# The first group norm's mean, from rounded parts in four 512-column matmuls

### What is the reference?

```python
def _normalize(x):
    mu = jnp.mean(xf, axis=-1, keepdims=True)
    var = jnp.mean(jnp.square(xf - mu), axis=-1, keepdims=True)
    return (xf - mu) * lax.rsqrt(var + LN_EPS)

def _conformer_conv_branch(a, a_gate, z, conv_w, conv_b, gn_g, gn_b):
    h = a * jax.nn.sigmoid(a_gate)
    h = lax.conv_general_dilated(h, ...31 taps, one channel each...) + conv_b
    hn = _normalize(h.reshape(b_, s_, B_GROUPS, E_B // B_GROUPS)).reshape(b_, s_, E_B)
    hn = hn * gn_g + gn_b
    return jax.nn.silu(hn) * jax.nn.silu(z)
```

### What was edited?

The first half's convolved tiles are rounded by ScalarE (`mean_hi`, behind the drain of the second `za` unit) and the rest is taken by VectorE (`mean_lo`, one unit later) into the upper half of `b_parts`, which is free between the mask weights of the start and the parts of `y_a`. `conv_mean(0)` multiplies each part with the matrix of 1/128, 512 columns at a time. The second half stays as it was. Three semaphores of the start are joined in one to make room for the new ones.

```diff
--- before.py
+++ after.py
@@ -218,6 +218,7 @@
         reg_w = sb("reg_w", [P, UW])
         wsT = reg_w[:, 0:1024].rearrange("p (g i) -> p g i", g=KD)
         gn_sq = reg_w[:, 0:1024].rearrange("p (t s) -> p t s", t=NT)
+        mean_parts = b_parts[:, 4:8, :, :]
         wsT_hi, wsT_lo = b_hi[:, 4:8, :], b_lo[:, 4:8, :]
         bs_bc = reg_w[:, 1024:2048].rearrange("p (g i) -> p g i", g=KD)
         va = reg_w[:, 0:1024].rearrange("p (r n) -> p r n", r=NR)
@@ -242,6 +243,7 @@
         vec = vectors[:, 0:120]
         w_conv = vectors[:, 120:120 + TAPS * KD]
         vec2 = vectors[:, 120 + TAPS * KD:]
+        o128_r = o128[:, :].bitcast(F32R)
         fm = sb("fm", [P, KD])
         r_bc = sb("r_bc", [P, S])
         r8_bc = sb("r8_bc", [P, S])
@@ -293,8 +295,8 @@
         names = """loaded0 loaded1 loaded2 wi_T wi_ready x_loaded0 x_loaded1 vec_loaded vec2_loaded early_loaded
             late_loaded consts hi_ready lo_ready multiplied act_drained dve_drained vchain achain
             ssq_ready inv_ready root_ready scale_ready second_hi numbers half_lo xr_ready first_loaded first_hi first_lo in_hi
-            in_lo xr_T xT_loaded pT_hi pT_lo wsT_sb wsT_hi wsT_lo rowsum_mm bs_ready
-            h_ready tap parts_copied parts_added conv_mean d_ready gsq_ready gvar_ready gstd_ready grcp_ready gbc_ready
+            in_lo xr_T xT_loaded pT_hi wsT_sb wsT_hi early_lo rowsum_mm bs_ready
+            h_ready tap parts_copied parts_added conv_mean d_ready mean_hi mean_lo gsq_ready gvar_ready gstd_ready grcp_ready gbc_ready
             hn_ready silu_ready yb_ready stats_v vn_ready mixed y_a ya_hi
             ya_lo yb_hi yb_lo mg_hi mg_lo x1_hi x1_lo gate_sig
             b2_hi b2_lo rb_ready rcol_ready gfree dots
@@ -304,7 +306,7 @@
             yc_lo m2_hi m2_lo x4_hi x4_lo r4_ssq r4_ready sq_up h_hi h_lo fin_y
             fin_ssq fin_inv fin_std fin_out fin_act fin_g fin_bias fin_part most_mm stored bias_reloaded0 bias_reloaded1 mg_added km_step
             mx_ready up_summed x3_ready u_gated sel_ready branch_half m2_T out_half x1_rows x1_T x1_sq gate_half ple_scaled x2_rows x2_T x2_sq xg_rows xg_sq
-            diag_ready rbc_T wo_half x4_T x4_ready bv_zero bv_hi bv_lo mix_ready lam_exp lam_ready""".split()
+            diag_ready rbc_T wo_half x4_T x4_ready bv_zero bv_hi mix_ready lam_exp lam_ready""".split()
         sems = {n: sem(n) for n in names}
         loaded = [sems["loaded0"], sems["loaded1"], sems["loaded2"]]
         bias_loaded = [sems["bias_loaded0"], sems["bias_loaded1"]]
@@ -694,8 +696,14 @@
                     act.activation(rstd[:, :], rinv[:, :], ACT.Sqrt).then_inc(Sm["root_ready"], 1)
                 if kind == "zb":
                     act.wait_ge(Sm["y_a"], j + 1)
+                    if j == 2:
+                        act.wait_ge(Sm["conv_mean"], 2)
                     act.activation(b_hi[:, 2 * j:2 * j + 2, :], mix[:, 2 * j:2 * j + 2, :], ACT.Copy
                                    ).then_inc(Sm["ya_hi"], 1)
+                if c == FIRST["za"] + 2:
+                    act.wait_ge(Sm["tap"], TAPS * NT)
+                    act.wait_ge(Sm["rowsum_mm"], 2)
+                    act.activation(mean_parts[:, :, 0, :], conv[:, 0:NT, :], ACT.Copy).then_inc(Sm["mean_hi"], 1)
                 if c == GN_AT + 1:
                     gn_square(0)
                 if c == GN_AT + 2:
@@ -1118,11 +1126,11 @@
                     ve.wait_ge(Sm["early_loaded"], 64)
                     ve.memset(wsT[64:P, :, 0:64], 0.0).then_inc(Sm["wsT_sb"], 1)
                     ve.wait_ge(Sm["wsT_hi"], 1)
-                    split_lo(wsT_lo, reg_w[:, 0:1024].rearrange("p (t s) -> p t s", t=4), wsT_hi, "wsT_lo")
+                    split_lo(wsT_lo, reg_w[:, 0:1024].rearrange("p (t s) -> p t s", t=4), wsT_hi, "early_lo")
                     ve.wait_ge(Sm["pT_hi"], 1)
-                    split_lo(c_lo[:, 0:2, :], pT_raw, c_hi[:, 0:2, :], "pT_lo")
+                    split_lo(c_lo[:, 0:2, :], pT_raw, c_hi[:, 0:2, :], "early_lo")
                     ve.wait_ge(Sm["bv_hi"], 1)
-                    split_lo(bias_lo, bias_v, bias_hi, "bv_lo")
+                    split_lo(bias_lo, bias_v, bias_hi, "early_lo")
                 if c == 10:
                     for g in range(KD):
                         ve.wait_ge(Sm["rowsum_mm"], g // 4 + 1)
@@ -1160,6 +1168,9 @@
                              "ya_lo")
                 if c == GN_AT + 5:
                     gn_scale(0)
+                if c == FIRST["za"] + 3:
+                    ve.wait_ge(Sm["mean_hi"], 1)
+                    split_lo(mean_parts[:, :, 1, :], conv[:, 0:NT, :], mean_parts[:, :, 0, :], "mean_lo")
                 if c >= 3:
                     conv_taps(TAPS_A_STEP + TAPS_MORE.get(c, 0))
                 if c == GN_AT:
@@ -1194,7 +1205,7 @@
             def drain_pa(j):
                 ve.wait_ge(Sm["act_drained"], drained_count(FIRST["ga"] + j))
                 if j == 0:
-                    ve.wait_ge(Sm["pT_lo"], 1)
+                    ve.wait_ge(Sm["early_lo"], 2)
                 drain(FIRST["pa"] + j, merged[:, 2 * j:2 * j + 2, :], gate_a[:, 2 * j:2 * j + 2, :])
 
             drain_pa(0)
@@ -1875,6 +1886,14 @@
                     pe.wait_ge(Sm["mix_ready"], KD)
                 else:
                     pe.wait_ge(Sm["hn_ready"], 2)
+                if b == 0:
+                    pe.wait_ge(Sm["mean_lo"], 1)
+                    for h in range(2):
+                        for part in range(2):
+                            ins = pe.matmul(M[h][:, :], o128_r, mean_parts[:, 2 * h:2 * h + 2, part, :],
+                                            start=part == 0, stop=part == 1)
+                        ins.then_inc(Sm["conv_mean"], 1)
+                    return
                 for t in range(NT):
                     ins = pe.matmul(M[t // 2][:, S * (t % 2):S * (t % 2) + S], o128[:, :], conv[:, 4 * b + t, :],
                                     start=True, stop=True)
@@ -1903,7 +1922,7 @@
                 kind, j = UNITS[c]
                 if kind == "v":
                     if j == 0:
-                        pe.wait_ge(Sm["bv_lo"], 1)
+                        pe.wait_ge(Sm["early_lo"], 3)
                     rows_out(c, a_hi, a_lo, slice(j, j + 2))
                 elif c == 0:
                     first_unit()
@@ -1912,7 +1931,7 @@
                 else:
                     columns(c, a_hi, a_lo)
                 if c == 8:
-                    pe.wait_ge(Sm["wsT_lo"], 1)
+                    pe.wait_ge(Sm["early_lo"], 1)
                     for h in range(2):
                         four = slice(2 * h, 2 * h + 2)
                         pe.matmul(M[2 + h][:, :], ones_r, wsT_hi[:, four, :], start=True, stop=False)
@@ -1991,7 +2010,7 @@
                 pe.wait_ge(Sm["x2_rows"], 2 * p + 2)
                 turned(x_res, p, x2_T_bank, "x2_T")
 
-            pe.wait_ge(Sm["pT_lo"], 1)
+            pe.wait_ge(Sm["early_lo"], 2)
             pe.wait_ge(Sm["hn_ready"], 4)
             per_layer(FIRST["ple"], M[0:2])
             pe.wait_ge(Sm["mg_lo"], 2)
```

### Where does the old version spend its time?

The page is one execution under the profiler, slowest core; times in us unless marked ns, Lnnn a source line. Parts: engine busy times, 40 slices in busy tenths (PEclk is TensorE's granted clock), DMA queues, the critical chain, the costliest instruction groups (busy, mean ns, idle before and its releaser), DMA issues.

```text
span 743.9 us, 10985 instructions
## 1 busy us (share of the span) xinstructions
PE 735.9 (99%) x4296; PEld 643.3 (86%) x4296; DVE 561.4 (75%) x900; ACT 407.3 (55%) x508; POOL 149.3 (20%) x96
## 2 busy tenths in 40 slices
PE   8999999999999999999999999999999999999996
PEld 8888999999988888998889787878889888888885
DVE  6879998997676876789998875556956655665665
ACT  6745635466674646755665556654436454444444
POOL 3399788971000000000031400000000000000000
PEclk9999999999999999999999999999999999999999
DMA  9866565546564696574456656455654556446521
GB/s 323 268 178 219 171 212 181 182 141 220 171 196 143 217 341 193 170 219 128 164 170 198 188 167 198 128 172 198 222 172 141 182 188 225 165 175 226 180 103 57
DMA packets 101120, 139.29 MB, mean 187 GB/s; under 512 B 4657, under 2 KB 75217, under 8 KB 101074
## 3 DMA queue, kind: packets, MB, share of 16 engines
q1 hardware_dynamic: 98242, 133.68, 54.9%
q10 hardware_dynamic: 2352, 3.40, 1.3%
q0 software_dynamic: 480, 1.57, 0.8%
HBM read 134.46 MB, written 4.19 MB: 186 GB/s over the span
## 4 chain that ended last, share of the span: by engine, by line
PE 90%; DVE 6%; ACT 2%; issue 1%; POOL 1%; DMA 1%; SPq 0%; DVEq 0%; ACTq 0%
PE sums L1760 16%; PE sums L1728 12%; PE sums L1730 12%; PE sums L1729 12%; PE sums L1763 8%; PE misc L2200 4%; PE misc L2202 4%; PE misc L2203 4%; PE misc L1760 2%; DVE sums L1067 2%; PE misc L1763 1%; PE misc L1728 1%; PE misc L1729 1%; PE misc L1730 1%; PE misc L1681 1%; DVE s_abc L1155 1%
## 5 line engine op out<-in xcount | busy, mean ns | idle before, releaser
L572 ACT ACTIVATE s_whi<-s_raw 128x2048 fp32r<-128x2048 f32 x93 | 175.0, 1882 | 59.3 <-PE sums L1730 37.2
L998 DVE TENSOR_TENSOR s_wlo<-s_raw,s_whi 128x2048 fp32r<-128x2048 f32 x69 | 154.2, 2235 | 63.0 <-ACT s_whi L572 62.4
L515 POOL TENSOR_TENSOR s_wlo<-s_raw,s_whi 128x1024 fp32r<-128x1024 f32 x46 | 113.2, 2489 | 13.1 <-ACT s_whi L572 13.0
L1067 DVE SCALAR_TENSOR_TENSOR sums<-s_reg_d,s_vectors,sums 128x256 f32<-128x256 f32 x232 | 92.8, 483 | 0.0
L1728 PE MATMUL sums<-s_a_parts,s_whi 128*128 128x256 f32 x320 | 91.2, 285 | 0.0
L1729 PE MATMUL sums<-s_a_parts,s_whi 128*128 128x256 f32 x320 | 90.5, 283 | 0.0
L1730 PE MATMUL sums<-s_a_parts,s_wlo 128*128 128x256 f32 x320 | 90.5, 283 | 0.0
L921 ACT ACTIVATE s_whi<-s_raw 128x2048 fp32r<-128x2048 f32 x29 | 55.7, 1920 | 62.3 <-PE sums L1763 49.0
L1760 PE MATMUL sums<-s_a_parts,s_whi 128*128 128x512 f32 x336 | 83.8, 391 | 0.0
L1728 PE MATMUL sums<-s_whi,s_b_parts 128*128 128x512 f32 (+1 forms) x196 | 77.2, 394 | 0.0
L1729 PE MATMUL sums<-s_wlo,s_b_parts 128*128 128x512 f32 (+1 forms) x196 | 76.0, 388 | 0.0
(11 more groups left out here) (354 smaller groups left out, 1391.7 us busy)
## 6 DMA issues: line engine op xcount, KB each, us to landing
s_raw<-in_w_in SPq DMA_DIRECT2D x61, 1024.0 KB, 5.4
s_raw<-in_w_up SPq DMA_DIRECT2D x16, 1024.0 KB, 5.4
s_raw<-in_w_down SPq DMA_DIRECT2D x16, 1024.0 KB, 5.8
s_raw<-in_w_pa SPq DMA_DIRECT2D x6, 1024.0 KB, 5.0
s_raw<-in_w_pb SPq DMA_DIRECT2D x6, 1024.0 KB, 5.1
s_raw<-in_w_out SPq DMA_DIRECT2D x4, 1024.0 KB, 5.0
s_raw<-in_w_ple_gate SPq DMA_DIRECT2D x4, 1024.0 KB, 5.8
s_raw<-in_w_o SPq DMA_DIRECT2D x4, 1024.0 KB, 5.1
```

Of the source, the lines that this page charges most:

```text
L515: gp.tensor_tensor(wlo[:, c % SLOTS, cols], raw[:, c % SLOTS, cols], whi[:, c % SLOTS, cols].bitcast(F32), ALU.subtract).then_inc(Sm["pool ...
L572: act.activation(ring_view(whi, c), ring_view(raw, c), ACT.Copy).then_inc(Sm["hi_ready"], 1)
L998: ve.tensor_tensor(dst, src, part.bitcast(F32), ALU.subtract).then_inc(Sm["lo_ready"], 1)
L1067: ve.scalar_tensor_tensor(dst, h_pad[:, t, k:k + S], col(w_conv, k * KD + t), acc, ALU.mult, ALU.add).then_inc(Sm["tap"], 1)
```

### How fast was the old version?

| what | value |
|---|---|
| median of 3 runs | 745.41 us (745.36 to 745.44) |
| the profiled execution | 745.7 us, its span 743.9 us |
| TensorE matmul busy (PE) | 735.9 us, 99% of the span |
| VectorE busy (DVE) | 561.4 us, 75% |
| ScalarE busy (ACT) | 407.3 us, 55% |
| GpSimd busy (POOL) | 149.3 us, 20% |
| PE on the chain that ended last | 90%; DVE 6%; ACT 2% |

### Faster or slower?

| what | before | after |
|---|---|---|
| median | 745.42 us (745.36 to 745.44, 4 runs) | 751.11 us (750.38 to 751.29, 4 runs) |
| the profiled execution, its span | 745.7 us, 743.9 us | 751.29 us, 749.5 us |

What follows compares the result with a forecast made beforehand. TensorE, busy 99% of the span, was taken to set the pace. Its 0.8 us gain goes into a wait; the split's 2.2 + 1.2 = 3.4 us, taken as +3.0 us, gives 748.4 us, range 746.3 to 749.7.

Steps and rivals of the forecast that it cites:

- The gain: First half's mean on TensorE: four matmuls take 0.92 us where passes took 1.73 us, saving 0.8 us that only lengthens a wait.
- The split's price: VectorE's 1,024-word subtraction before the centering: about 2.2 us waiting for GpSimd plus 1.2 us of its own, 3.4 us.
- what delays the centering delays TensorE one for one: At the first half's variance matmuls: any delay of VectorE's centering reaches TensorE in full; +3.0 us was taken.
- the later waits for GpSimd: On VectorE's path after the split, up to the centering: such waits may absorb or add some tenths to a microsecond.
- 3.0 us of delay: The loss taken for the whole kernel, from the split's 3.4 us ahead of the centering; nothing behind gives it back.
- 0.8 us by which TensorE comes sooner: The shorter mean brings TensorE to the variance matmuls 0.8 us sooner, which only lengthens its wait there.
- 0.2 us of wait before: In the kernel before, TensorE already waits 0.2 us at the first half's variance matmuls for the centering's chain.

### Why the prediction had the direction right and the size too small

The kernel became 5.7 us slower (745.42 to 751.11 us); the prediction said 3.0 us slower, at most 4.3.

**The main cause.** The change puts a 1,024-word subtraction (the split) on VectorE, into the work that must be done before it centers the convolved tiles. The split took 3.42 us and moved the centering from 151.35 to 154.50 us. TensorE, with the variance matmuls next in its order, waited 4.4 us in place of 0.2 us, and while it was empty its granted clock fell from 2.4 to 1.2 GHz. With the wait filled by matmuls that nothing reads, the clock stayed up and the kernel took 748.90 us: 3.5 us of the loss is the delay, 2.2 us the clock. In the three kernels whose centering was not late the loss was gone: 745.50 us with the split left out, 744.30 us with the centering moved ahead of other work of VectorE, and 744.34 us (one run) with GpSimd quiet, which made the split short.

**The gain was sized rightly and was lost.** Four matmuls of 512 columns were said to take 0.92 us in place of 1.73 us, and to lengthen a wait and nothing else. In the run with GpSimd quiet, where the chain of waits passes through them, they took 0.92 us. With the split and the low part left out of the mean, the time was 745.50 us, the same as before, with a wait of 1.5 us. With the split kept and the fp32 passes put back it was 751.39 us. So the new matmuls neither cost nor bring anything that shows while TensorE waits for the centering. With the centering moved ahead of the other work of its step the kernel took 744.30 us, 1.1 us less than before: there the gain is kept.

**The split's price was right.** The split was put at 2.2 us behind GpSimd's subtraction and 1.2 us of its own, 3.4 us; it took 3.42 us, and with GpSimd quiet beside it 1.22 us. The Trainium skill, "SBUF — State Buffer", section "SBUF: two separate sides", says that a VectorE operation with two SBUF inputs and a GpSimd operation that reads SBUF exclude each other for a whole instruction; the traces agree, since GpSimd's next multiply took 2.28 us behind the split where it took 1.29 us before.

**The step that failed** is "what delays the centering delays TensorE one for one", with the clock put at nothing. Up to the centering the forecast held: the later waits for GpSimd neither absorbed nor added anything that shows, and counted from the work ahead of the split the centering came 3.40 us later. The forecast took 3.0 us of the 3.4 us, allowing for such waits; with the clock kept up the kernel lost 3.5 us, so this part was 0.5 us too small. But the forecast took TensorE to run at full speed as soon as its data came. It had been empty from 152.4 us; from about 155.4 to 162.2 us the granted clock was half. The eight variance passes took 3.58 us in place of 1.89 us, and the products behind them came every 0.21 us in place of 0.12 us until the clock was back: 2.2 us between the medians. The forecast's own terms (3.0 us of delay, 0.8 us by which TensorE comes sooner, 0.2 us of wait before) add up to a wait of about 4 us, and no term of the sum asked what a wait of that length does to the engine.

The Trainium skill, "TensorE: Matmul & The Clock Gate", section "What's actually happening", says that the slow clock is the default and activity releases it; the trace agrees, in that the clock fell in the wait and rose 5.4 us after the work resumed at 156.83 us.

### What carries over to other kernels?

When a change takes work from the engine that sets the pace and gives another engine a piece of work for it, look at which of the two waits for the other where they next meet. Here TensorE waited already, so its gain was worth nothing and the other engine's work counted in full. When a new wait of several us on TensorE comes out of the sum, price the clock as well: in this kernel 4.4 us of emptiness cost 2.2 us more behind it. If such a wait has to stay, check in the program's order what stands ahead of the awaited step: moving the centering ahead of the other work of its step turned the loss of 5.7 us into a gain of 1.1 us.

### What did the runs show of the hardware that was not expected?

- The clock fell in waits of 4.4 and 3.6 us, not in one of 1.5 us. In the wait of 4.4 us TensorE had been empty for about 3.0 us when it fell; it then took 5.4 us of work at half rate until it rose. In the wait of 3.6 us (the split kept, the fp32 passes back) these were about 2.5 and 5.7 us.
- The times of the two kernels with the half clock spread more (750.38 to 751.29 us and 750.42 to 751.52 us) than those of the others (745.39 to 745.58 us for the one without the split), and their faster runs had a higher mean granted clock (0.997 against 0.993). So the price of the clock varied from run to run by about 1 us; the profiled execution of the changed kernel, where it was 2.5 us, was the slowest of its four.
- VectorE's taps, which read one operand from PSUM, kept 3.5 us per nine beside GpSimd's subtractions; of VectorE's operations from 112 to 160 us only those with both operands in SBUF were stretched.
